# Group 0 of a fused decoder layer: order of the first loads, of three preparations and of one chunk

### What is the reference?

```python
h = x @ w_in
x_q, x_kv, k_rope_raw, gate_a, u_pool, gate_b = split(h)
# mixer A: latent attention, 4 heads of 128 + 64 rotary, causal
q = (rms_norm(x_q, q_norm_g) @ w_uq)            # 512 -> 4*192
kv = (rms_norm(x_kv, kv_norm_g) @ w_ukv)        # 256 -> 4*(128+128)
q_rope, k_rope = apply_rope(q_rope, cos, sin), apply_rope(k_rope_raw, cos, sin)
y_a = softmax_causal(q k^T * 192**-0.5) v * silu(gate_a)
# mixer B: windows 2/4/8/16 over time, four groups of 128 channels
pooled = mean_over_window(u_pool) - u_pool
y_b = (pooled @ pool_w per group) * pool_scale * silu(gate_b)
x = layer_norm(alpha * x + concat(y_a, y_b) @ w_out)
```

### What was edited?

The constants and positions are issued on ScalarE's queue, and pool_scale is no longer broadcast and multiplied into pool_w: it is loaded as four columns, divided by the window, and applied as the scale of the activation that evacuates the chunks U, in every group. GpSimd issues x without waiting for the fold's weights. VectorE evacuates the fold ahead of that preparation. w_ukv is staged in pT and w_uq in three quarters of xres, each issued at an earlier event; their casts are split, that of w_ukv before the roped key and that of w_uq after the keys. The roped key's chunk of group 0 runs ahead of the sums of squares, and the sines of group 0 (angles) ahead of the evacuation of the q and kv chunks. Two scratch slots of pT move by one, and with them the exponential that waits for them.

```diff
     pool_w = din("pool_w", [128, 4, 128])
-    pool_scale = din("pool_scale", [1, 512])
+    pool_scale = din("pool_scale", [128, 4])
     w_out = din("w_out", [128, 8, 1024])
...
         smalls = sb("smalls", [128, 8], F32)
+        pscale = sb("pscale", [128, 4], F32)
         Kn_flat = sb("Kn", [128, 4 * S], BF16)
...
         pT = pT_flat[:].rearrange("p (a b) -> p a b", a=RINGED)
-        by_cos = pT[:, 3, :].bitcast(F32)
-        by_sin = pT[:, 4, :].bitcast(F32)
+        by_cos = pT[:, 4, :].bitcast(F32)
+        by_sin = pT[:, 5, :].bitcast(F32)
         rs = sb("rs", [128, 4, 2, 2], F32)
...
         stg_ut = Vaug_flat[:, 0:8192].bitcast(F32).rearrange("p (h g d) -> p h g d", h=2, g=4)
-        stg_uq = Kn_flat[:, 0:6144].bitcast(F32).rearrange("p (k c) -> p k c", k=4)
-        stg_ukv = xres[:, 2:4, :]
+        stg_uq = xres[:].rearrange("p t c -> p (t c)")[:, 1024:4096].rearrange("p (k c) -> p k c", k=4)
+        stg_ukv = pT_flat[:, 0:4096].bitcast(F32).rearrange("p (k c) -> p k c", k=2)
         stg_pw = on_flat[:, 0:1024].bitcast(F32).rearrange("p (g c) -> p g c", g=4)
-        stg_ps = qr_flat[:, 0:1024].bitcast(F32).rearrange("p (g c) -> p g c", g=4)
...
             sp.dma_start(out=stg_pw, in_=pool_w).then_inc(d_fold, 16)
-            sp.dma_start(out=stg_ps.rearrange("p g c -> p (g c)"), in_=pool_scale.broadcast_to([128, 512])).then_inc(d_fold, 16)
             sp.dma_start(out=stg_ut[:, 0], in_=w_ut[:, 0]).then_inc(d_fold, 16)
             sp.dma_start(out=stg_ut[:, 1], in_=w_ut[:, 1]).then_inc(d_fold2, 16)
-            sp.dma_start(out=cols[:], in_=cst_cols).then_inc(d_consts, 16)
-            sp.dma_start(out=gcol[:], in_=g_cols).then_inc(d_consts, 16)
-            sp.dma_start(out=poolc[:].rearrange("p g t -> p (g t)"), in_=pool_c).then_inc(d_consts, 16)
-            sp.dma_start(out=posi, in_=pos_g[0:1, :].broadcast_to([128, TG])).then_inc(d_pos, 16)
-            sp.wait_ge(d_win[1], 16)
+            sp.wait_ge(d_x[0], 32)
             sp.dma_start(out=stg_ukv, in_=w_ukv).then_inc(d_wukv, 16)
-            sp.wait_ge(d_win[3], 16)
+            sp.wait_ge(d_win[2], 16)
             sp.dma_start(out=stg_uq, in_=w_uq).then_inc(d_wuq, 16)
...
             sp.dma_start(out=lnb_bc[:], in_=ln_b.broadcast_to([128, 1024])).then_inc(d_ln, 16)
-            sp.wait_ge(v_wukv, 2)
+            sp.wait_ge(v_wuq, 4)
             sp.wait_ge(v_pooled, 4)
...
         def pool_program(gp):
-            gp.wait_ge(d_fold, 48)
             for half in range(2):
...
                 if n == 0:
-                    gp.wait_ge(d_consts, 48)
+                    gp.wait_ge(d_consts, 64)
                 else:
...
-                pe.wait_ge(v_pw, 4)
-                pe.wait_ge(d_fold, 48)
+                pe.wait_ge(d_fold, 32)
                 for kc in range(8):
...
                 early_chunk(0, i)
+            bank_left(0, 0)
+            chunk(0, KR_AT, RING[0])
             pe.wait_ge(d_mats, 16)
...
                 for j, (kind, i) in enumerate(MIDDLE):
-                    if n == 0 and 1 <= j <= 4:
+                    if n == 0 and j <= 4:
                         continue
...
+            def angles(n):
+                act.wait_ge(g_tab, 8 * n + 8)
+                for tab in (tab_cos, tab_sin):
+                    act.activation(out=tab[:], in_=tab[:], func=AF.Sin, scale=cols[:, 3:4]).then_inc(a_sin, 1)
+
             def exponential(n, t):
...
                     act.wait_ge(p_pv, PV0[n])
-                if t == 3:
+                if t == 4:
                     act.wait_ge(v_second, NB * n + 8)
...
+            act.dma_start(out=cols[:], in_=cst_cols).then_inc(d_consts, 16)
+            act.dma_start(out=pscale[:], in_=pool_scale).then_inc(d_consts, 16)
+            act.dma_start(out=gcol[:], in_=g_cols).then_inc(d_consts, 16)
+            act.dma_start(out=poolc[:].rearrange("p g t -> p (g t)"), in_=pool_c).then_inc(d_consts, 16)
+            act.dma_start(out=posi, in_=pos_g[0:1, :].broadcast_to([128, TG])).then_inc(d_pos, 16)
             act.wait_ge(g_small, 2)
-            act.wait_ge(d_consts, 48)
+            act.wait_ge(d_consts, 64)
+            act.wait_ge(v_pw, 4)
             for i in range(7, 11):
                 act.wait_ge(p_chunk, made(0, i))
-                act.activation(out=ubuf[:, ORDER[i] - U, HALO:L], in_=banks[FIRST_BANK[i]], func=AF.Copy).then_inc(a_chunk, 1)
+                g = ORDER[i] - U
+                act.activation(out=ubuf[:, g, HALO:L], in_=banks[FIRST_BANK[i]], func=AF.Copy,
+                               scale=pscale[:, g:g + 1]).then_inc(a_chunk, 1)
+            angles(0)
             for i in range(EARLY):
...
                     moments(n - 1, (1, 2, 3))
-                act.wait_ge(g_tab, 8 * n + 8)
-                for tab in (tab_cos, tab_sin):
-                    act.activation(out=tab[:], in_=tab[:], func=AF.Sin, scale=cols[:, 3:4]).then_inc(a_sin, 1)
+                    angles(n)
                 for j, (kind, i) in enumerate(MIDDLE):
...
                             act.wait_ge(v_halo, n)
-                            act.activation(out=ubuf[:, c - U, HALO:L], in_=bank, func=AF.Copy).then_inc(a_chunk, 1)
+                            act.activation(out=ubuf[:, c - U, HALO:L], in_=bank, func=AF.Copy,
+                                           scale=pscale[:, c - U:c - U + 1]).then_inc(a_chunk, 1)
...
             def prepare_pool():
-                ve.wait_ge(d_fold, 48)
+                ve.wait_ge(d_consts, 64)
                 for g in range(4):
-                    ve.scalar_tensor_tensor(out=stg_pw[:, g, :], in0=stg_pw[:, g, :], scalar=1.0 / POOL_W[g], in1=stg_ps[:, g, :],
-                                            op0=ALU.mult, op1=ALU.mult).then_inc(v_pw, 1)
-
-            def prepare_second():
+                    ve.tensor_scalar(out=pscale[:, g:g + 1], in0=pscale[:, g:g + 1], scalar1=1.0 / POOL_W[g], scalar2=None,
+                                     op0=ALU.mult).then_inc(v_pw, 1)
+
+            def prepare_kv():
                 ve.wait_ge(d_wukv, 16)
...
                                      scalar2=None, op0=ALU.mult).then_inc(v_wukv, 1)
+
+            def prepare_q():
                 ve.wait_ge(d_wuq, 16)
...
                     return n_win
-                run = pws[:, g % 2, :] if n else xres[:, g % 2, 0:TG]
+                run = pws[:, g % 2, :] if n else xres[:, 0, g % 2 * TG:g % 2 * TG + TG]
                 ve.tensor_tensor_scan(out=run, data0=token, data1=left, initial=0.0 if first else wlast[:, g:g + 1],
...
                 tok0 = n % NTG * TG
-                if n == 0 and h == 0:
-                    ve.wait_ge(v_wuq, 4)
                 ve.wait_ge(p_second, NS * n + SECOND_NO[h])
...
             n_win = 0
+            evacuate_fold()
             prepare_pool()
-            evacuate_fold()
             for k, g in enumerate((3, 2, 0, 1)):
...
                     finish(n - 1, 2)
+                if n == 0:
+                    prepare_kv()
                 roped_key(n)
-                if n == 0:
-                    prepare_second()
                 ve.wait_ge(a_rms, 6 * n + 6)
...
                     n_win = window(n, 3, 0, n_win)
+                else:
+                    prepare_q()
                 query(n, 0)
...
     made = {"w_in": w_in, "w_kr": w_kr, "w_ut": w_ut, "w_uq": w_uq, "w_ukv": w_ukv, "g_cols": g_cols,
-            "pool_w": w["pool_w"].transpose(1, 0, 2), "pool_scale": w["pool_scale"].reshape(1, 512),
+            "pool_w": w["pool_w"].transpose(1, 0, 2), "pool_scale": w["pool_scale"].reshape(4, 128).T,
             "w_out": w["w_out"].reshape(8, 128, 1024).transpose(1, 0, 2), "ln_g": w["ln_g"], "ln_b": w["ln_b"]}
```

### What does the profiler show before the change?

How to read it: one execution, slowest core, us unless ns; L and a number is a source line. 1 busy time by engine, 2 the same in 40 slices (tenths; PEclk the granted TensorE clock), 3 DMA queues, 4 the chain that set the end, 5 groups by cost and what they waited for, 6 DMA issues and landing times.

```text
span 1280.9 us, 29380 instructions; the slowest of 8 cores (1278.7 to 1280.9 us)
## 1 busy us (share of the span) xinstructions
PE 1230.6 (96%) x10528; PEld 652.6 (51%) x10528; DVE 776.4 (61%) x1317; ACT 757.7 (59%) x1281; POOL 388.1 (30%) x354
## 2 busy tenths in 40 slices
PE   4599999999999999999999999999999999999996
PEld 3244554645544454554744445464564445455463
DVE  2545758375286857638258684936627776663835
ACT  0446555756655565664855556475675556656583
POOL 5205151150243415041051514216015250603302
PEclk9799999999999999999999999999999999999998
DMA  8962406033052513306006060603403232230301
GB/s 160 207 167 39 136 18 156 3 82 92 2 121 53 122 53 83 92 2 173 3 22 152 24 151 2 166 9 68 107 2 97 78 97 78 51 123 2 112 23 67
DMA packets 28364, 102.26 MB, mean 80 GB/s; under 512 B 3520, under 2 KB 3776, under 8 KB 27328
## 3 DMA queue, kind: packets, MB, share of 16 engines
q1 hardware_dynamic: 22464, 77.64, 20.4%
q0 software_dynamic: 5760, 22.74, 12.0%
HBM read 89.56 MB, written 33.55 MB: 96 GB/s over the span
## 4 chain that ended last, share of the span: by engine, by line
PE 86%; ACT 8%; DMA 2%; issue 2%; DVE 1%; ACTq 0%; POOL 0%; SPq 0%; DVEq 0%; POOLq 0%
PE pb L452 22%; PE ps L452 17%; PE ps L548 10%; PE ps L531 9%; PE pb L531 9%; ACT pT L811 8%; PE pb L597 5%; PE pb L489 4%; PE ps L483 2%; PE ps L489 2%; PE pb L661 2%; PE pb L456 1%; PE ps L479 1%; PE pb L479 1%; DMA xT<-x_tr 1%
## 5 line engine op out<-in xcount | busy, mean ns | idle before, releaser
L452 PE MATMUL pb<-xT,w_in_bf 128*128 128x512 bf16 x1296 | 303.1, 381 | 2.2 <-DMA xT<-x_tr 2.2
L811 ACT ACTIVATE pT<-ps 128x1024 bf16<-128x1024 f32 x272 | 275.0, 1022 | 35.5 <-PE ps L548 17.8
L452 PE MATMUL ps<-xT,w_in_bf 128*128 128x512 bf16 x1008 | 232.6, 379 | 0.0
L452 PEld LDWEIGHTS pb<-xT,w_in_bf 128*128 128x128 bf16 x1296 | 125.6, 98 | 153.1 <-issue 9.2
L388 POOL TENSOR_SCALAR_AFFINE_SELECT pT<-pT 128x256 bf16<-128x256 bf16 x32 | 13.9, 433 | 549.1 <-ACT pT L811 549.0
L548 PE MATMUL ps<-qn,Kn 64*128 64x512 bf16 (+3 forms) x1280 | 166.1, 345 | 8.6 <-DVE qn L988 3.8
L452 PEld LDWEIGHTS ps<-xT,w_in_bf 128*128 128x128 bf16 x1008 | 96.7, 98 | 108.6 <-issue 0.4
L597 PEld LDWEIGHTS pb<-Vaug,pT 64*128 64x128 bf16 x3584 | 126.0, 94 | 38.9
L597 PE MATMUL pb<-Vaug,pT 64*128 64x129 bf16 x3584 | 142.4, 217 | 0.0
L1057 DVE RECIPROCAL rs<-pb 128x4 f32<-128x4 f32 x64 | 11.4, 179 | 214.4 <-PE pb L597 110.2
L531 PE MATMUL pb<-w_out_bf,yT 128*128 128x512 bf16 x512 | 120.4, 379 | 0.0
(11 more groups left out here) (126 smaller groups left out, 1798.5 us busy)
## 6 DMA issues: line engine op xcount, KB each, us to landing
xres<-x SPq DMA_DIRECT2D x64, 512.0 KB, 8.5
out<-xres SPq DMA_DIRECT2D x63, 512.0 KB, 4.2
xT<-x_tr POOLq DMA_DIRECT2D x32, 512.0 KB, 11.3
scrX<-positions SPq DMA_DIRECT2D x16, 256.0 KB, 9.2
Vaug<-w_ut SPq DMA_DIRECT2D x2, 1024.0 KB, 13.1
w_in_bf<-w_in POOLq DMA_DIRECT2D x2, 1024.0 KB, 35.2
w_out_bf<-w_out POOLq DMA_DIRECT2D x1, 2048.0 KB, 60.6
w_in_bf<-w_in POOLq DMA_DIRECT2D x3, 512.0 KB, 17.1
```

The costliest lines, as they stand in the source:

```text
L452: m = pe.matmul(banks[bank], lhsT=w_in_bf[:, ORDER[i], kc, :], rhs=xT[:, n % 2, kc, :], start=(kc == 0), stop=(kc == 7))
L811: act.activation(out=pT[:, t % RINGED, :], in_=scores[(t + 1) % 2][:], func=AF.Exp, scale=SCALE).then_inc(a_exp, 1)
```

### How long did it take before?

| what | value |
|---|---|
| time, median of 3 (lowest to highest) | 1283.52 us (1281.81 to 1336.63) |
| the profiled execution's own time | 1281.93 us |
| its span, slowest of 8 cores | 1280.9 us |
| TensorE matmul busy | 1230.6 us, 96% |
| VectorE, ScalarE, GpSimd busy | 61%, 59%, 30% |
| granted clock of TensorE, 20 to 25, 25 to 30, 30 to 35 us | 1.00, 0.71, 0.95 |
| the same, 50 to 55, 55 to 60, 60 to 70 us | 0.60, 0.50, 0.77 |
| DMA share, 0 to 10, 10 to 20, 20 to 25 us | 0.74, 0.78, 1.01 |
| 32 input matmuls from 35.55 us | 6.91 us |
| w_uq issued | at 37.09 us |
| roped key's chunk | from 48.92 us, 1.06 us |

### Faster or slower?

About level: a run takes 0.45% less time than it did.

The changed kernel takes 1276.56 us (median of 5, 1276.28 to 1276.59) against 1282.4 us for the kernel of before in the same session. The ratio is 0.9955 with a 95% interval of 0.9941 to 0.9968: 5.8 us faster. In some executions of a kernel the cores of one die run at a lower clock and take longer; all ratios here leave those out, as do the experiments' medians of before, while it would move the other medians by at most 0.4 us.

What follows compares the result with a forecast made beforehand. TensorE was taken as bound by its waits around the change and as the full engine (96% busy) elsewhere. Terms 12.4 + 1 + 1 - 1.3 - 1.5 = 11.6 us off 1283.5 gave 1271.9, rounded to 1272 us, range 1265 to 1279.

Steps and rivals of the forecast that it cites:

- The start of the chunks moves by about 0: Start of the kernel: x lands near 20 to 23 us, the fold starts 1 to 3 us later, input chunks gain about 0.
- Up to 1.8 us of clock come back with the first 32 matmuls: First 32 matmuls, no longer after an idle stretch: 8.75 us could fall towards 6.91 at full clock; counted as 1 us.
- The hole of 12.4 us between the sums of squares and w_ukv goes, with the sines done before: TensorE's wait from 49.0 to 61.37 us goes, with cast ahead, chunk in earlier idle time, sines done before: 12.4 us gained.
- About 1 us of slow clock is saved: On TensorE after the hole that follows the sums of squares: about 1 us of slow clock goes with it.
- Two more table loads, one exposed, 1.3 us: On ScalarE: two more table loads of 1.28 us each, perhaps one exposed, costing 1.3 us.
- 1 to 2 us of waiting for w_uq: w_uq took 21.9 us to land and is wanted 12 us sooner: 1 to 2 us lost, counted as 1.5.
- The way to a slower kernel: x halves w_ut's rate, fold starts about 10 us later, hole only moves forward: 1285 us; over 2% slower, chance 0.02.

### Why the time fell in the stated range, with half the gain that was forecast

The forecast was 1272 us (1265 to 1279), a gain of 11.6 us; measured were 1276.56 us, a gain of 5.8 us. The direction and the range held. **The main cause of the outcome:** the new order of casts, chunks and small loads is worth 14 us, and sending x at once, part of the same change, takes 8 of them back. With x and the rest of GpSimd's first transfers held until the first half of w_ut has landed, and all else as changed, the kernel took 1268.3 us (ratio to before 0.9891, interval 0.9876 to 0.9906). x at once delays the small loads, the tables of cosine and sine wait for the last of them, and two engines that work in program order stand behind the tables.

That the time fell in the range is in part luck: the terms of the forecast that came true are not those that made the gain. In the traces the first matmul with w_uq comes 5.8 us sooner in the changed kernel. Of these, on the slowest cores, 4.2 us are the earlier start of the input chunks (forecast: nothing), 1.8 us the shorter time of the first 48 input matmuls (forecast: 1), and 0.8 us the stretch from their end to the first matmul with w_ukv, 14.66 us against 15.45 (forecast: 12.4); 1.0 us is lost behind it. With x held, that stretch is 3.5 us, so 11.9 of the 12.4 us do come.

The columns of the table: the kernel of before; the changed one; the changed one with x held until w_ut's first half has landed; the changed one with the tables' two inputs first in their queue and GpSimd waiting for those alone; the kernel of before with x sent at once and nothing else changed.

| us | before | changed | x held | x at once, tables early | before, x at once alone |
|---|---|---|---|---|---|
| tables' inputs landed | 19.9 | 28.7 | 17.3 | 16.1 | 35.9 |
| first input chunk | 26.80 | 22.64 | 23.77 | 26.54 | 27.79 |
| first matmul with w_ukv | 61.37 | 54.61 | 46.78 | 47.77 | 67.64 |
| first matmul with w_uq | 70.74 | 64.98 | 56.90 | 58.30 | 77.58 |
| kernel, median | 1282.4 | 1276.56 | 1268.3 | 1269.0 | 1289.0 |

The 1282.4 us are of the changed kernel's own session (1283.52 us is the median of the three executions that were shown ahead of the forecast). Against the 1282.4 or 1282.48 us of its own session, the gain or loss of each kernel in the table is that of its w_uq row within 1.1 us, so nearly all of it is made before that matmul. The rows are of the slowest core and the cores of one run differ by up to 4.5 us in them; with the sines moved back, which is not in the table, the w_uq row gained 8.1 us and the kernel only about 6.

Point by point:

- *The start of the chunks moves by about 0.* Missed, to the good side: it moved from 26.80 to 22.64 us. The fold was expected 1 to 3 us later than at 14.50 and started 3.5 us sooner (10.95 us). With x held the fold starts at 8.77 us and the chunks at 23.77 us. So 3.0 of the 4.2 us come without x at once, with the small loads out of w_ut's queue and the multiplication no longer ahead of the fold, which were not tested apart, and 1.1 us come with x at once. In the kernel of before, x at once alone moved the chunks to 27.79 us. Both of these last differences are within what cores of one run differ by.
- *Up to 1.8 us of clock come back with the first 32 matmuls.* Held: 31 recorded ones took 6.85 us at the full clock, 32 took 8.75 us before. With x held they took 9.10 us, at a stretch whose granted clock was 0.66, after 4.99 us of idle time.
- *The hole of 12.4 us between the sums of squares and w_ukv goes, with the sines done before.* This is the step that failed. It took the tables to be ready when ScalarE came to the sines; they were ready at 31.8 us before. In the changed kernel ScalarE came to the sines at 30.3 us and the tables were ready at 43.0 us, since the positions landed at 28.7 us and not at 19.9. ScalarE sat idle for 12.83 us with the q and kv chunks not evacuated, and the hole moved ahead of the sums of squares, 9.60 us long. The first w_ukv matmul came 6.8 us sooner, of which the earlier start and the faster first matmuls are 6.0. The forecast said that x shares the DMA engines with w_ut, but followed only the large transfers and none of the five small ones (2 to 256 KB).
- *About 1 us of slow clock is saved.* Missed: the 16 matmuls of the roped key took 1.92 us (1.06 before) and the first gate chunk's 8 took 3.41 us (2.49 before), against 1.73 us for the next 8. The granted clock stood at 0.50 from 45 to 60 us.
- *Two more table loads, one exposed, 1.3 us.* Nearly: up to 85 us there are four loads against three, so one more and not two. One, 1.28 us at 52.09 us, lies on the chain ahead of the norm of q; before, too, one lay on the chain, at 50.58 us.
- *1 to 2 us of waiting for w_uq.* It didn't come: w_uq landed at 52.7 us, and its first matmul was at 64.98. With early tables TensorE waited 0.97 us there, but not for the transfer: w_uq had landed at 53.1 us, and VectorE took up its cast only at 55.95 us, behind the keys.
- *The way to a slower kernel.* It named x slowing w_ut by 10 us. In the changed kernel the two halves of w_ut landed 9.3 and 15.4 us after issue, against 11.3 and 15.0 before. But the trap was real: x at once alone, put into the kernel of before, took 1289.0 us, 6.5 us slower (ratio 1.0052, interval 1.0037 to 1.0067). There the halves of w_ut took 14.0 and 20.1 us and the positions 28.3 against 12.2, and the first sum of squares came at 53.09 us and not at 46.38, behind the tables in GpSimd's program.

That the tables are the path by which x at once costs time was tested by itself. With x at once, but positions and the tables' columns first in their queue and GpSimd waiting for just those two, the kernel took 1269.0 us (0.9892, interval 0.9872 to 0.9911), although its first input chunk came at 26.54 us and not at 22.64. Two smaller repairs gave nothing: with the sines moved back behind the norms the kernel took 1275.59 us (GpSimd's squares still stood behind the tables, and the roped key now waited for the sines), and with the positions issued first it took 1276.11 us (GpSimd still waited for poolc, which landed at 28.8 us).

On why small loads suffer most: in the trace of the changed kernel each small load on ScalarE's queue lands 4 to 7 us behind the one ahead of it (5.0, 11.0, 17.7, 22.0, 28.7 us), whatever its size. With x held, the same five landed at 4.2, 10.1, 11.9, 14.3 and 17.3 us. The second of them landed nearly as late with x held, as x was sent only at 9.25 us there; it is the three behind it that x delays, by 6 to 11 us. The Trainium skill, page "DMA: Bandwidth & Descriptors", section "Queues, rings and completion order", says that each DMA engine takes turns between its queues, packet by packet. The traces agree in so far as x on GpSimd's queue slows loads on SyncE's and ScalarE's; no run here looked at the turns themselves, so why the small loads wait is argued and not shown.

### What carries over to other kernels?

When a large transfer is sent sooner, list the small loads that share the DMA engines with it, and ask which engine waits for the last of them and what stands behind that wait in its program. Wait for what an instruction reads, not for a counter of all constants. And when a change bundles several moves, the trace after it shows the new chain from its first step: here one row, the positions' 25.8 us, pointed at the part that took back 8 of 14 us. A forecast that lands in its range can still have the main step wrong, so check the terms one by one.

### What did the runs show of the hardware that was not expected?

- In these traces a small load's place in its queue counted more than its size. A load of 2 KB issued second, at 1.49 us, landed at 11.0 us; the 256 KB of positions landed at 8.1 us when issued first and at 28.7 us when issued fifth; and the fifth of five loads landed near 29 us whether it was the positions or the 32 KB of poolc.
- The same table instructions on GpSimd took 0.77, 1.51, 1.49 and 1.27 us in the kernel with early tables and 1.79, 2.02, 2.31 and 1.58 us in the changed one, where VectorE worked on the windows meanwhile: 14.1 us for all eight with their gaps, against 11.2 us. The Trainium skill, page "SBUF — State Buffer", section "SBUF: two separate sides", says that VectorE and GpSimd share one pair of ports and that one of them holds it for a whole instruction, VectorE among others when both its inputs are in SBUF, as those of the windows' scans are. The traces agree in so far as GpSimd's instructions grew by 0.3 to 1.0 us beside scans of 1.2 us, and not beside VectorE's casts out of PSUM in the kernel with early tables; no run tested the ports as the cause.
- Evacuating a chunk of 128x512 on ScalarE took 0.60 us with a plain copy (kernel of before) and 0.69 us with the scale read from a tile (changed kernel).
